# Norms with split output: scaled tiles held in PSUM, two to a bank in three banks, rounded and subtracted from there

## The chip, the cores and the metric
The kernel runs on one core of a Trainium2 chip. Its engines run side by side and meet only at semaphores: TensorE (PE in the profile, PEld its weight loads), VectorE (DVE), ScalarE (ACT), GpSimd (POOL), and SyncE (SP), which issues most transfers. Measured is the device time of one execution in microseconds; less is better.

## The reference, cut to what matters
Two networks of two layers each, over 256 tokens of 1024 features (and 256 context tokens in the first). Everything that the change touches is a norm whose output is multiplied with weights:

```python
def _rmsnorm(h, g):
    y = h32 * lax.rsqrt(jnp.mean(h32 * h32, axis=-1, keepdims=True) + NORM_EPS)
    return (y * g.astype(jnp.float32)).astype(h.dtype)

def _modnorm(h, g, shift, scale):
    return _rmsnorm(h, g) * (1.0 + scale) + shift

def _ffn_half(h, g, shift, scale, gate, w_in, w_out):
    a, b = jnp.split(_modnorm(h, g, shift, scale) @ w_in, 2, axis=-1)
    ...
        u = rmsnorm(x, ln1_w[l])
        proj = u @ w_in[l]
        ...
        x = x + peer_ffn(rmsnorm(x, ln2_w[l]), peer_wq[l], ...)
    return rmsnorm(x, lnf_w)
```

The products need more accuracy than one fp32r factor carries, so each factor is split into a rounded part and the rest, and each product is three matmuls.

## The kernel before
Features lie on the partitions (KD = 8 groups of 128), tokens on the free axis. `x` holds 512 tokens (256 of the sequence, 256 of the context) in the first network and 256 in the second. The program is a list of stages; every stage writes out by hand what each engine does, in order, and an engine goes through its stages without a scheduler.

Weights come as 528 blocks of 1 MB through a ring of four. For each block ScalarE writes a rounded copy (line 232, two halves) and GpSimd the rest (line 260, `leave_rest`: ring minus rounded, two halves, one instruction of 128x1024 each, both inputs in SBUF). `rounded` has two buffers, so the copies of a stage's first two blocks are made ahead, during the norm before it (`lead`), and GpSimd's four instructions for them run then too. TensorE waits for `rest_done` of each half of a block and multiplies in `product` (lines 244 to 246).

`Norm` (line 449 on): ScalarE squares x, TensorE sums over the partitions, VectorE keeps the sum (line 540), TensorE spreads it, ScalarE takes the root (line 495), VectorE the reciprocal (line 542), which stands as `rstd` in a PSUM bank. Then come the tiles of 128x256: 16 in a norm of 512 tokens, 8 in one of 256. For tile i, VectorE scales: x times gain times rstd into `u` in SBUF (line 558, counted in `scaled`); ScalarE adds the shift and rounds `u` into `parts[0]` (line 507, `input_rounded`); VectorE takes `u` plus shift minus the rounded part into `parts[1]` (line 551 in `rest_of`, `input_split`). VectorE's order is three scalings, then remainder and scaling in turn, the remainder two tiles behind. TensorE's `input_tile(k)` waits for the tiles of feature group k: two in a norm of 512 tokens, one in a norm of 256.

Nine norms split their output. In the order of the program: N1 to N3 before `FeedForwardIn` with 512 tokens, N4 before `Retention` (512), N5 before `FeedForwardIn` (256), N6 and N8 (`second_norm`) before `ProjectIn`, N7 and N9 (`expert_norm`) before `PeerRoute`. `FeedForwardIn` and `ProjectIn` take each feature group k of the first half through both halves of blocks 0 and 1 before the next k, which is three products (nine matmuls) with the first three halves and then one that needs GpSimd's fourth instruction. `PeerRoute` takes the two halves of block 0 only, six matmuls per group. `Retention` starts with one half of block 0, three matmuls per group. Norms without split output (one before `Fourier`, two in the second network) leave `u` in SBUF.

Of the kernel before, what the change touches and what calls it, by code (L numbers as in the profile page):

```python
# [10 lines left out]
ACT = mybir.ActivationFunctionType  # L11
# [5 lines left out]
N = 256  # L17
KD = D // P
# [51 lines left out]
def columns(table, name, layer=0, width=None):  # L70
    a, b = VEC[name]
    if width is None:
        return table[:, a:b]
    return table[:, a + layer * width:a + (layer + 1) * width]


class Signals:


    def __init__(self, nc, ctx):  # L80
        self.nc, self.ctx, self.sems, self.total = nc, ctx, {}, {}
# [98 lines left out]
class Stage:  # L180
# [54 lines left out]
    def lead(self, act, blocks=ROUNDED):  # L235

        for j in range(self.led, blocks):
            self.round(act, j)
        self.led = max(self.led, blocks)
# [26 lines left out]
    def act(self, act, link):  # L266
        pass

    def dve(self, dve, link):
        pass  # L270
# [178 lines left out]
class Norm(Stage):  # L449
# [5 lines left out]
    TILE = 32  # L455

    def __init__(self, chip, out, sq, small, tokens, bank, mod=None, gain=None, parts=None, kept=None, tables=None, mods=None,
                 lead=None):
        super().__init__(chip)
        self.kept, self.tables = kept, tables  # L460
        self.t, self.mod, self.gain = tokens, mod, gain
        self.mods, self.first_mods = mods, lead
        self.u, self.sq, self.parts = out, sq, parts
        self.part, self.rt = small
        self.rstd = chip.ps[:, bank, 0:tokens]
        self.squared = chip.signals("squared", 4)
        self.summed = chip.signals("squares_summed", 1)
        self.part_kept = chip.signals("square_sums_kept", 1)
        self.mean = chip.signals("mean_square_ready", 1)
        self.root = chip.signals("root_ready", 1)  # L470
        self.tiles = [(d, s) for d in range(KD) for s in range(tokens // N)]
        self.scaled = chip.signals("scaled", len(self.tiles))
        self.rounded = chip.signals("input_rounded", len(self.tiles) if parts else 0)
        self.input_split = chip.signals("input_split", len(self.tiles) if parts else 0)

    def act(self, act, link):
        c, nc = self.chip, self.nc
        early = isinstance(self.before, (Project, PeerExperts))
        if not early:
            act.wait_ge(self.chip.stage_done, self.index)  # L480
        if self.first_mods:
            lead = self.first_mods
            act.wait_ge(lead.padded.sem, lead.padded.at(1))
            v = columns(c.vec, "cond").rearrange("p (k s) -> p k s", s=2)
            nc.scalar.activation(lead.cond[:, :, 0:2], v, ACT.Silu).then_inc(lead.silu.sem, 1)
            act.wait_ge(c.x_loaded, 16)
        for d in range(0, KD, 2):
            if early:
                act.wait_ge(self.before.x_ready.sem, self.before.x_ready.at(d + 2))
            nc.scalar.activation(self.sq[:, d:d + 2, :], c.x[:, d:d + 2, 0:self.t], ACT.Square)\  # L490
                .then_inc(self.squared.sem, 1)
        if self.next is not None and not self.first_mods:
            self.next.lead(act, 1)
        act.wait_ge(self.mean.sem, self.mean.at(1))
        nc.scalar.activation(self.rt, c.ps[:, 1, 0:self.t], ACT.Sqrt, bias=columns(c.vec, "eps"), scale=1.0 / (D * self.TILE))\
            .then_inc(self.root.sem, 1)
        if self.next is not None:
            self.next.lead(act)
        if self.first_mods:
            self.first_mods.keep_rows(act, 0)  # L500
        if self.parts or self.mod is not None:
            for i, (d, s) in enumerate(self.tiles):
                cols = slice(s * N, (s + 1) * N)
                bias = self.mods[:, 3 * self.mod, d, s:s + 1] if self.mod is not None else 0.0
                act.wait_ge(self.scaled.sem, self.scaled.at(i + 1))
                to = self.parts[0][:, d, cols] if self.parts else self.u[:, d, cols]
                last = nc.scalar.activation(to, self.u[:, d, cols], ACT.Identity, bias=bias)
                if self.parts:
                    last.then_inc(self.rounded.sem, 1)
            if not self.parts:  # L510
                last.then_inc(self.chip.stage_done, 1)
        if self.tables:
            self.tables.issue(act)
# [18 lines left out]
    def dve(self, dve, link):  # L532
        c, nc = self.chip, self.nc
        if self.first_mods:
            nc.vector.memset(self.first_mods.cond, 0.0).then_inc(self.first_mods.padded.sem, 1)
        dve.wait_ge(self.chip.stage_done, self.index)
        for tiles, kept in self.kept or ():
            nc.vector.tensor_copy(kept, c.x[:, tiles, 0:self.t])
        dve.wait_ge(self.summed.sem, self.summed.at(1))
        nc.vector.tensor_copy(self.part, c.ps[:, 0, 0:self.t]).then_inc(self.part_kept.sem, 1)  # L540
        dve.wait_ge(self.root.sem, self.root.at(1))
        link(nc.vector.reciprocal(self.rstd, self.rt))
        if self.first_mods:
            self.first_mods.add(dve, link, 0)

        def rest_of(i):
            d, s = self.tiles[i]
            cols = slice(s * N, (s + 1) * N)
            shift = self.mods[:, 3 * self.mod, d, s:s + 1] if self.mod is not None else 0.0
            dve.wait_ge(self.rounded.sem, self.rounded.at(i + 1))  # L550
            nc.vector.scalar_tensor_tensor(self.parts[1][:, d, cols], self.u[:, d, cols], shift,  # L551
                                           self.parts[0].bitcast(F32)[:, d, cols], ALU.add, ALU.subtract)\
                .then_inc(self.input_split.sem, 1)

        for i, (d, s) in enumerate(self.tiles):
            cols = slice(s * N, (s + 1) * N)
            gain = self.gain[:, d:d + 1] if self.mod is None else self.mods[:, 3 * self.mod + 1, d, s:s + 1]
            last = nc.vector.scalar_tensor_tensor(self.u[:, d, cols], c.x[:, d, cols], gain, self.rstd[:, cols],
                                                  ALU.mult, ALU.mult)
            last.then_inc(self.scaled.sem, 1)  # L560
            if self.parts and i >= 2:
                rest_of(i - 2)
        if self.parts:
            rest_of(len(self.tiles) - 2)
            rest_of(len(self.tiles) - 1)
            dve.wait_ge(self.input_split.sem, self.input_split.at(len(self.tiles)))
            dve.sem_inc(c.stage_done, 1)
        elif self.mod is None:
            dve.wait_ge(self.scaled.sem, self.scaled.at(len(self.tiles)))
            dve.sem_inc(self.chip.stage_done, 1)  # L570
# [590 lines left out]
B_U = 56 * N  # L1161
B_SQ = B_U + KD * N
# [36 lines left out]
def second_input(chip):  # L1199

    return chip.parts_at(B_SQ, KD, N), chip.parts_at(B_U, KD, N)
# [1021 lines left out]
G_SQ = 0  # L2223
# [3 lines left out]
def expert_input(chip):  # L2227

    return chip.x_parts[:, :, 0:N], chip.x_parts[:, :, N:]


def kept_input(chip):

    most = KD - 1
    mods = chip.all_mods[:].rearrange("p l a d s -> p (l a d s)")[:, 0:N].rearrange("p (d n) -> p d n", d=1)
    return [(slice(0, most), chip.at(G_KEPT, most, N)), (slice(most, KD), mods)]
# [447 lines left out]

def second_norm(chip, gain, split=False, tables=None):
    small = [chip.at(B_SMALL + i * N, N) for i in range(2)]
    return Norm(chip, chip.at(B_U, KD, N), chip.at(B_SQ, KD, N), small, N, 5, gain=gain, parts=second_input(chip) if split else None, tables=tables)


def expert_norm(chip, gain):  # L2690
    small = [chip.at(G_SMALL + i * N, N) for i in range(2)]
    return Norm(chip, chip.x[:, :, N:], chip.at(G_SQ, KD, N), small, N, 2, gain=gain, parts=expert_input(chip), kept=kept_input(chip))


def second_network(chip, start):
# [336 lines left out]
```

## Time and profile before

| | us |
|---|---|
| median of 3 runs | 4960.34 (4957.78 to 4962.18) |
| the profiled execution | 4957.67 |
| its span | 4955.9 |
| TensorE busy | 4523.0 (91%) |
| GpSimd busy | 2803.8 (57%) |
| ScalarE busy | 1760.5 (36%) |
| VectorE busy | 1591.1 (32%) |

The span is the stretch between the first and the last record of the core. The timeline counts microseconds from its start, and gives each instruction its start and its own duration; instructions of one engine can overlap a little, so the distance between two starts can be less than a duration. In square brackets stands how long the engine was idle before, and what released it. The granted clock is TensorE's, 1.00 for 2.4 GHz and 0.50 for 1.2 GHz.

### The profile page before, as it was taken

The numbers are of one execution on the slowest core, as the hardware profiler recorded it, in microseconds if no ns is written. First come the engines' busy times: TensorE is split into PE (matmuls) and PEld (weight loads), VectorE is DVE, ScalarE is ACT, GpSimd is POOL, SyncE is SP. The second block draws the span as 40 slices with busy tenths as digits, with TensorE's granted clock in tenths as the row PEclk, the third lists the DMA queues.
The fourth block names the chain that finished last, engine by engine and source line by source line (L and its number), as shares of the span: only waits on it lengthen the run. The fifth ranks groups of instructions, "written<-read, shape, count | busy, mean of one in ns | idle before, by whom it ended". The sixth has DMA issues, their size and how long they took to land.

```text
span 4955.9 us, 72697 instructions
## 1 busy us (share of the span) xinstructions
PE 4523.0 (91%) x29978; PEld 4068.8 (82%) x29978; DVE 1591.1 (32%) x3005; ACT 1760.5 (36%) x2705; POOL 2803.8 (57%) x1354
## 2 busy tenths in 40 slices
PE   8998999999989898998867999999998866999999
PEld 5777777787878797977866999999976865999998
DVE  2211211121023332444678111112444668111112
ACT  3223322232133243441233444444441233444444
POOL 3342333444345276830467888887740457888887
PEclk9999999999999999978888999999987888999999
DMA  6623264222223144430130555554430130454544
GB/s 263 237 92 87 110 238 178 94 87 100 92 96 119 69 157 160 164 110 1 52 111 7 180 184 180 185 179 175 179 127 1 52 111 1 179 185 179 185 179 151
DMA packets 94371, 648.49 MB, mean 131 GB/s; under 512 B 9824, under 2 KB 16224, under 8 KB 16608
## 3 DMA queue, kind: packets, MB, share of 16 engines
q1 hardware_dynamic: 87120, 633.21, 35.0%
q10 hardware_dynamic: 7056, 12.49, 1.1%
q8 instruction: 146, 2.39, 0.2%
q14 instruction: 49, 0.40, 0.0%
HBM read 641.46 MB, written 4.19 MB: 130 GB/s over the span
## 4 chain that ended last, share of the span: by engine, by line
PE 83%; DVE 12%; ACT 2%; issue 1%; POOL 1%; DMA 1%; SPq 0%; DVEq 0%; ACTq 0%; POOLq 0%
PE ps L244 23%; PE ps L245 23%; PE ps L246 23%; PE ps L2511 3%; PE ps L399 1%; PE ps L1407 1%; PE ps L1438 1%; DVE arena L2073 1%; DVE x L728 1%; PE ps L1760 1%; PE ps L1807 1%; PE ps L970 1%; DMA arena<-in_mod_weights 1%; PE ps L1419 1%; ACT rounded L232 1%
## 5 line engine op out<-in xcount | busy, mean ns | idle before, releaser
L260 POOL TENSOR_TENSOR ring_rest<-ring,rounded 128x1024 fp32r<-128x1024 f32 x1032 | 2509.4, 2455 | 1625.3 <-ACT rounded L232 1356.9
L244 PE MATMUL ps<-part,rounded 128*128 128x256 f32 (+1 forms) x5760 | 1838.7, 319 | 107.5 <-DVE part L551 47.5
L245 PE MATMUL ps<-part,rounded 128*128 128x256 f32 (+1 forms) x5760 | 1826.6, 317 | 0.0
L246 PE MATMUL ps<-part,ring_rest 128*128 128x256 f32 (+1 forms) x5760 | 1824.9, 317 | 0.0
L244 PEld LDWEIGHTS ps<-part,rounded 128*128 128x128 f32 x5760 | 1111.7, 193 | 212.8 <-DVE part L551 44.2
L246 PEld LDWEIGHTS ps<-part,ring_rest 128*128 128x128 f32 x5760 | 1111.1, 193 | 68.7
L245 PEld LDWEIGHTS ps<-part,rounded 128*128 128x128 f32 x5760 | 1112.0, 193 | 66.6
L232 ACT ACTIVATE rounded<-ring 128x1024 fp32r<-128x1024 f32 x528 | 527.5, 1050 | 697.9 <-PE ps L246 692.1
L244 PE MATMUL ps<-x_parts,rounded 128*128 128x256 f32 x2304 | 656.0, 285 | 11.6 <-DVE x_parts L551 10.2
L2633 ACT ACTIVATE rounded<-ring 128x1024 fp32r<-128x1024 f32 x504 | 531.6, 1055 | 375.4 <-DMA ring<-in_weights 368.3
L245 PE MATMUL ps<-x_parts,rounded 128*128 128x256 f32 x2304 | 654.0, 284 | 0.0
L246 PE MATMUL ps<-x_parts,ring_rest 128*128 128x256 f32 x2304 | 653.9, 284 | 0.0
L244 PEld LDWEIGHTS ps<-x_parts,rounded 128*128 128x128 f32 x2304 | 444.4, 193 | 13.4 <-DVE x_parts L551 11.6
L245 PEld LDWEIGHTS ps<-x_parts,rounded 128*128 128x128 f32 x2304 | 444.5, 193 | 0.0
L246 PEld LDWEIGHTS ps<-x_parts,ring_rest 128*128 128x128 f32 x2304 | 444.4, 193 | 0.0
L2663 DVE TENSOR_TENSOR ps<-ps,arena 128x256 f32<-128x256 f32 x256 | 160.1, 626 | 677.6 <-ACT ps L2612 677.6
L2666 DVE TENSOR_TENSOR part<-ps,part 128x256 fp32r<-128x256 f32 x256 | 108.8, 425 | 522.3 <-ACT part L2618 522.3
L647 ACT ACTIVATE arena<-ps 128x512 f32<-128x512 f32 (+1 forms) x88 | 47.9, 544 | 617.8 <-PE ps L246 617.8
L2612 ACT ACTIVATE ps<-ps 128x256 f32<-128x256 f32 x256 | 94.2, 368 | 411.2 <-PE ps L246 411.2
L661 DVE TENSOR_TENSOR part<-ps,arena 128x512 f32<-128x512 f32 (+1 forms) x88 | 55.0, 625 | 561.9 <-ACT arena L647 561.9
L728 DVE SCALAR_TENSOR_TENSOR x<-ps,mods,x 128x256 f32<-128x256 f32 x80 | 31.9, 475 | 511.6 <-PE ps L246 511.6
L664 DVE TENSOR_TENSOR part<-part,part 128x512 fp32r<-128x512 f32 (+1 forms) x88 | 129.6, 1473 | 142.5 <-ACT part L651 142.5
(325 smaller groups left out, 4169.4 us busy)
## 6 DMA issues: line engine op xcount, KB each, us to landing
ring<-in_weights SPq DMA_DIRECT2D x528, 1024.0 KB, 4.8
arena<-in_mod_weights SPq DMA_DIRECT2D x72, 1024.0 KB, 7.8
arena<-bias_scratch ACTq DMA_DIRECT2D x2, 2048.0 KB, 11.2
bias_scratch<-arena ACTq DMA_DIRECT2D x1, 3072.0 KB, 32.1
x<-in_x SPq DMA_DIRECT2D x1, 2048.0 KB, 9.8
arena<-in_keys ACTq DMA_DIRECT2D x2, 1024.0 KB, 5.2
arena<-in_cst SPq DMA_DIRECT2D x1, 1216.0 KB, 28.6
arena<-in_expo ACTq DMA_DIRECT2D x1, 1024.0 KB, 4.8
```

The lines of the kernel that those rows point to most:

```text
L232: self.nc.scalar.activation(c.rounded[:, s % ROUNDED, half], c.ring[:, slot, half], ACT.Copy)\
L244: mm(out, w[0], a[0], start=start, stop=False)
L245: mm(out, w[0], a[1], start=False, stop=False)
L246: return mm(out, w[1], a[0], start=False, stop=stop)
L260: eng.tensor_tensor(c.ring_rest[:, slot, half], c.ring[:, slot, half], c.rounded[:, (self.s0 + r) % ROUNDED, half].bitcast(F32), ALU.subtr ...
L664: v.tensor_tensor(self.parts[1][:, j, :], self.h[:, j, :], self.parts[0].bitcast(F32)[:, j, :], ALU.subtract)\
L728: last = self.nc.vector.scalar_tensor_tensor(c.x[:, m, cols], c.ps[:, m, cols], gate, c.x[:, m, cols], ALU.mult, ALU.add)
L2511: last = self.nc.tensor.matmul(self.chip.ps[:, n % self.BANKS, i * P:(i + 1) * P], self.hot[:, n % self.BUFS, 0, i], self.hot[:, n % self. ...
L2612: copy(self.hidden(r), c.ps[:, r % 2, 0:N], ACT.Gelu).then_inc(self.gelu_ready.sem, 1)
L2633: self.nc.scalar.activation(c.rounded[:, (self.s0 + r) % ROUNDED, half], c.ring[:, f % RING, half], ACT.Copy)\
L2663: v.tensor_tensor(gelu, gelu, self.gates[:, :, bass.ds(b, 1)].rearrange("p t a -> p (t a)"), ALU.mult)\
L2666: v.tensor_tensor(self.parts[1][:, r % 2, :], gelu, self.parts[0].bitcast(F32)[:, r % 2, :], ALU.subtract)\
```

## The change
In norms with split output, the scaled tile no longer goes to `u` in SBUF but to PSUM. `scaled_tile(i)` gives its place: `group` tiles share a bank, and the banks are taken in turn from `slots`. The norms of the first network and `second_norm` put two tiles in a bank and use three banks (4, 5, 6, or 2, 3, 4); `expert_norm` puts one tile in a bank and uses four. ScalarE starts on a tile when all scaled tiles of its bank are written, VectorE starts on the remainders when all tiles of the bank are rounded, and a bank is written again when its remainders are taken. Norms without split output are as before.

```diff
@@ class Norm
-                 lead=None):
+                 lead=None, group=2, slots=(4, 5, 6)):
         super().__init__(chip)
+        self.group, self.slots = group, slots
...
+    def scaled_tile(self, i):
+
+        d, s = self.tiles[i]
+        if not self.parts:
+            return self.u[:, d, s * N:(s + 1) * N]
+        n, at = divmod(i, self.group)
+        return self.chip.ps[:, self.slots[n % len(self.slots)], at * N:(at + 1) * N]
+
+    def group_end(self, i):
+
+        return i // self.group * self.group + self.group if self.parts else i + 1
...
-                act.wait_ge(self.scaled.sem, self.scaled.at(i + 1))
+                act.wait_ge(self.scaled.sem, self.scaled.at(self.group_end(i)))
                 to = self.parts[0][:, d, cols] if self.parts else self.u[:, d, cols]
-                last = nc.scalar.activation(to, self.u[:, d, cols], ACT.Identity, bias=bias)
+                last = nc.scalar.activation(to, self.scaled_tile(i), ACT.Identity, bias=bias)
...
-            dve.wait_ge(self.rounded.sem, self.rounded.at(i + 1))
-            nc.vector.scalar_tensor_tensor(self.parts[1][:, d, cols], self.u[:, d, cols], shift,
+            dve.wait_ge(self.rounded.sem, self.rounded.at(self.group_end(i)))
+            nc.vector.scalar_tensor_tensor(self.parts[1][:, d, cols], self.scaled_tile(i), shift,
                                            self.parts[0].bitcast(F32)[:, d, cols], ALU.add, ALU.subtract)\
...
+        lag = (len(self.slots) - 2) * self.group
...
-            last = nc.vector.scalar_tensor_tensor(self.u[:, d, cols], c.x[:, d, cols], gain, self.rstd[:, cols],
+            reused = i - len(self.slots) * self.group
+            if self.parts and reused >= 0:
+                dve.wait_ge(self.input_split.sem, self.input_split.at(self.group_end(reused)))
+            last = nc.vector.scalar_tensor_tensor(self.scaled_tile(i), c.x[:, d, cols], gain, self.rstd[:, cols],
                                                   ALU.mult, ALU.mult)
...
-            if self.parts and i >= 2:
-                rest_of(i - 2)
+            if self.parts and i + 1 == self.group_end(i) and i >= lag:
+                for j in range(i + 1 - self.group - lag, i + 1 - lag):
+                    rest_of(j)
         if self.parts:
-            rest_of(len(self.tiles) - 2)
-            rest_of(len(self.tiles) - 1)
+            for j in range(len(self.tiles) - lag, len(self.tiles)):
+                rest_of(j)
@@ second_norm, expert_norm
+                slots=(2, 3, 4))
+                group=1, slots=(4, 5, 6, 7))
```

VectorE's queue in the first norm (N1), before: behind the modulation's additions it takes three scalings, then remainder (`part1_59<-arena_53,mods_57,part0_58`) and scaling in turn. In brackets stand the semaphores that a row waits for.

```order
6 L440 TENSOR_TENSOR mods_57<-mods_57,vec_55 128x16 [waits dve_link]
7 L558 SCALAR_TENSOR_TENSOR arena_53<-x_51,mods_57,ps 128x256 [waits dve_link]
8 L558 SCALAR_TENSOR_TENSOR arena_53<-x_51,mods_57,ps 128x256 x2
9 L551 SCALAR_TENSOR_TENSOR part1_59<-arena_53,mods_57,part0_58 128x256 [waits input_rounded]
10 L558 SCALAR_TENSOR_TENSOR arena_53<-x_51,mods_57,ps 128x256
11 L551 SCALAR_TENSOR_TENSOR part1_59<-arena_53,mods_57,part0_58 128x256 [waits input_rounded]
```

The same place after the change, where lines 558 and 551 are lines 575 and 564:

```order
6 L440 TENSOR_TENSOR mods_57<-mods_57,vec_55 128x16 [waits dve_link]
7 L575 SCALAR_TENSOR_TENSOR ps<-x_51,mods_57,ps 128x256 [waits dve_link]
8 L575 SCALAR_TENSOR_TENSOR ps<-x_51,mods_57,ps 128x256 x3
9 L564 SCALAR_TENSOR_TENSOR part1_59<-ps,mods_57,part0_58 128x256 [waits input_rounded] x2
10 L575 SCALAR_TENSOR_TENSOR ps<-x_51,mods_57,ps 128x256 x2
11 L564 SCALAR_TENSOR_TENSOR part1_59<-ps,mods_57,part0_58 128x256 [waits input_rounded] x2
12 L575 SCALAR_TENSOR_TENSOR ps<-x_51,mods_57,ps 128x256 [waits input_split] x2
```

Four scalings now stand ahead of the first remainder, then two and two in turn, and from the seventh tile on a scaling also waits for remainders.

VectorE's queue in the first expert norm (N7), before: behind the reciprocal come three scalings, which write over x, and then remainder and scaling in turn.

```order
835 L542 RECIPROCAL ps<-arena_53 128x256 [waits root_ready]
836 L558 SCALAR_TENSOR_TENSOR x_51<-x_51,vec_55,ps 128x256 [waits dve_link]
837 L558 SCALAR_TENSOR_TENSOR x_51<-x_51,vec_55,ps 128x256 x2
838 L551 SCALAR_TENSOR_TENSOR x_parts_52<-x_51,x_parts_52 128x256 [waits input_rounded]
839 L558 SCALAR_TENSOR_TENSOR x_51<-x_51,vec_55,ps 128x256
840 L551 SCALAR_TENSOR_TENSOR x_parts_52<-x_51,x_parts_52 128x256 [waits input_rounded]
```

The same place after the change:

```order
767 L555 RECIPROCAL ps<-arena_53 128x256 [waits root_ready]
768 L575 SCALAR_TENSOR_TENSOR ps<-x_51,vec_55,ps 128x256 [waits dve_link]
769 L575 SCALAR_TENSOR_TENSOR ps<-x_51,vec_55,ps 128x256 x2
770 L564 SCALAR_TENSOR_TENSOR x_parts_52<-ps,x_parts_52 128x256 [waits input_rounded]
771 L575 SCALAR_TENSOR_TENSOR ps<-x_51,vec_55,ps 128x256
772 L564 SCALAR_TENSOR_TENSOR x_parts_52<-ps,x_parts_52 128x256 [waits input_rounded]
773 L575 SCALAR_TENSOR_TENSOR ps<-x_51,vec_55,ps 128x256 [waits input_split]
```

The order stays, the tiles go through PSUM, and from the fifth tile on a scaling waits for remainders.

## Rows read from the trace of the kernel before

**Rows 1.** The page's chain of work that ended last, shares of the span.

```profile
PE 83%; DVE 12%; ACT 2%; issue 1%; POOL 1%; DMA 1%; SPq 0%; DVEq 0%; ACTq 0%; POOLq 0%
```

**Rows 2.** Lines of VectorE: instructions, min/median/max in ns, first and last start.

```profile
L551 DVE SCALAR_TENSOR_TENSOR part<-arena,mods,part x72: 468/473/2187, 41.7 to 1743.2; 128x256 fp32r<-128x256 f32 x72
L551 DVE SCALAR_TENSOR_TENSOR x_parts<-x,x_parts x16: 409/410/2195, 2507.2 to 4004.9; 128x256 fp32r<-128x256 f32 x16
L558 DVE SCALAR_TENSOR_TENSOR arena<-x,mods,ps x88: 464/473/482, 40.6 to 1742.0; 128x256 f32<-128x256 f32 x88
L664 DVE TENSOR_TENSOR part<-part,part x88: 425/1528/2617, 65.6 to 1874.2; 128x512 fp32r<-128x512 f32 x66, 128x256 fp32r<-128x256 f32 x22
L661 DVE TENSOR_TENSOR part<-ps,arena x88: 410/691/693, 63.3 to 1873.3; 128x512 f32<-128x512 f32 x66, 128x256 f32<-128x256 f32 x22
```

**Rows 3.** Timeline, N1: start us, us, instruction, count, idle before and releaser.

```profile
40.56 1.26 DVE L558 SCALAR_TENSOR_TENSOR arena<-x,mods,ps 128x256 f32<-128x256 f32 x3
41.08 1.31 ACT L507 ACTIVATE part<-arena,mods 128x256 fp32r<-128x256 f32 x3 [2.51 <-DVE arena L558]
...
43.06 0.80 PE L244 MATMUL ps<-part,rounded 128*128 128x512 f32 x1 [3.36 <-DVE part L551]
```

**Rows 4.** Timeline, N2, VectorE, GpSimd and TensorE.

```profile
554.37 9.26 POOL L260 TENSOR_TENSOR ring_rest<-ring,rounded 128x1024 fp32r<-128x1024 f32 x4 [19.59 <-ACT rounded L232]
...
560.59 1.26 DVE L558 SCALAR_TENSOR_TENSOR arena<-x,mods,ps 128x256 f32<-128x256 f32 x3
561.77 2.15 DVE L551 SCALAR_TENSOR_TENSOR part<-arena,mods,part 128x256 fp32r<-128x256 f32 x1
...
564.76 0.80 PE L244 MATMUL ps<-part,rounded 128*128 128x512 f32 x1 [8.32 <-DVE part L551]
```

**Rows 5.** Timeline, N4, VectorE and TensorE.

```profile
1370.71 2.07 DVE L551 SCALAR_TENSOR_TENSOR part<-arena,mods,part 128x256 fp32r<-128x256 f32 x1
...
1383.88 0.57 PE L244 MATMUL ps<-part,rounded 128*128 128x256 f32 x1
```

**Rows 6.** Timeline, N5, GpSimd and TensorE.

```profile
1730.54 9.66 POOL L260 TENSOR_TENSOR ring_rest<-ring,rounded 128x1024 fp32r<-128x1024 f32 x4 [8.03 <-ACT rounded L232]
...
1740.26 0.58 PE L244 MATMUL ps<-part,rounded 128*128 128x256 f32 x1 [1.49 <-POOL ring_rest L260]
```

**Rows 7.** Timeline, N6, GpSimd, VectorE and TensorE.

```profile
1957.12 9.47 POOL L260 TENSOR_TENSOR ring_rest<-ring,rounded 128x1024 fp32r<-128x1024 f32 x4 [19.17 <-ACT rounded L232]
...
1962.55 1.81 DVE L551 SCALAR_TENSOR_TENSOR part<-arena,part 128x256 fp32r<-128x256 f32 x1
...
1964.42 0.58 PE L244 MATMUL ps<-part,rounded 128*128 128x256 f32 x1 [5.39 <-DVE part L551]
```

**Rows 8.** Stretches of N6: busy by engine (count), granted clock, DMA share, GB/s.

```profile
core 0: us, PE busy (x) PEld busy (x) DVE busy (x) ACT busy (x) POOL busy (x), PEclk, DMA share, GB/s
1964.00:1968.00 4.00, 3.58 (x15) 3.35 (x16) 4.00 (x7) 0.83 (x2) 2.59 (x2) 0.50 0.00 0
1968.00:1985.00 17.00, 16.18 (x135) 15.98 (x135) 2.46 (x7) 6.48 (x12) 8.68 (x4) 1.00 0.75 276
```

**Rows 9.** Timeline, N7, VectorE and TensorE.

```profile
2507.18 0.65 DVE L551 SCALAR_TENSOR_TENSOR x_parts<-x,x_parts 128x256 fp32r<-128x256 f32 x1
...
2507.89 0.58 PE L244 MATMUL ps<-x_parts,rounded 128*128 128x256 f32 x1 [4.23 <-DVE x_parts L551]
2508.15 2.19 DVE L551 SCALAR_TENSOR_TENSOR x_parts<-x,x_parts 128x256 fp32r<-128x256 f32 x1
2510.40 0.58 PE L244 MATMUL ps<-x_parts,rounded 128*128 128x256 f32 x1 [0.86 <-DVE x_parts L551]
...
2514.19 0.28 PE L246 MATMUL ps<-x_parts,ring_rest 128*128 128x256 f32 x1
```

**Rows 10.** Two lines of VectorE that touch PSUM: min/median/max in ns.

```profile
L728 DVE SCALAR_TENSOR_TENSOR x<-ps,mods,x x80: 473/474/485, 439.6 to 1943.8; 128x256 f32<-128x256 f32 x80
L2663 DVE TENSOR_TENSOR ps<-ps,arena x256: 604/626/644, 2717.4 to 4937.3; 128x256 f32<-128x256 f32 x128
```

More of the change, by code:

```diff
@@ L2686, in second_norm @@
     small = [chip.at(B_SMALL + i * N, N) for i in range(2)]
-    return Norm(chip, chip.at(B_U, KD, N), chip.at(B_SQ, KD, N), small, N, 5, gain=gain, parts=second_input(chip) if split else None, tables=tables)
+    return Norm(chip, chip.at(B_U, KD, N), chip.at(B_SQ, KD, N), small, N, 5, gain=gain, parts=second_input(chip) if split else None, tables=tables,
+                slots=(2, 3, 4))
 def expert_norm(chip, gain):
     small = [chip.at(G_SMALL + i * N, N) for i in range(2)]
-    return Norm(chip, chip.x[:, :, N:], chip.at(G_SQ, KD, N), small, N, 2, gain=gain, parts=expert_input(chip), kept=kept_input(chip))
+    return Norm(chip, chip.x[:, :, N:], chip.at(G_SQ, KD, N), small, N, 2, gain=gain, parts=expert_input(chip), kept=kept_input(chip),
+                group=1, slots=(4, 5, 6, 7))
 def second_network(chip, start):
```

## The prediction
> **What bounds the kernel now.** I read the page's chain of work first, then the groups by line with their spread, then the timeline around each of the nine norms that split their output. TensorE is 83% of the chain and VectorE 12% [rows 1]: a norm matters only through the moment at which TensorE can start on its output, or, where VectorE feeds TensorE tile by tile, through VectorE's whole run. Call the scaling instruction (line 558) S and the remainder (line 551) R. Line 551 has a median of 473 ns and a maximum of 2187 ns, line 558 never passes 482 ns [rows 2]. The same contrast stands in the feed-forward stage, where GpSimd works all the time: the remainder that reads two SBUF tensors (line 664) goes from 425 to 2617 ns, the product that reads one from PSUM and one from SBUF (line 661) stays at 693 ns or less [rows 2]. The timeline shows what the long ones wait for: in the second norm GpSimd's four instructions run from 554.37 to 563.63, R of tile 0 starts at 561.77 and ends at 563.92, just behind them, and TensorE starts at 564.76 [rows 4]. So each norm but the first loses 1.6 us of VectorE time or more, in the instructions on which TensorE's start hangs. In the first norm R is never held up, S and R follow each other every 0.39 us, and TensorE starts 2.50 us after the first S (40.56 to 43.06) [rows 3].
>
> **The change, part by part.**
> S writes PSUM instead of SBUF. No row has this instruction. Nearest below: S as it is, 473 ns [rows 2]. Nearest above: line 2663, which writes 256 columns to PSUM in 626 ns [rows 10], but reads its second input with a stride. I take 473, because reading PSUM costs nothing (next edit) and S already reads PSUM.
> R reads its first input from PSUM. The same form is in the trace: line 728, scalar_tensor_tensor from PSUM with a mods scalar, has a median of 474 ns, R now 473 [rows 2, 10]. Price zero, and by line 661 the stall goes too.
> The Trainium skill (page "VectorE: DVE Perf Modes", section on the TRN2 errata) has a rule against this change: a VectorE instruction with a PSUM source pays 62 cycles more than one with SBUF sources. At its 0.96 GHz that would be an estimated 65 ns for each R, and the sum below would come out near -4.5 us in place of -6.1; rows 2 and 10 show 1 ns.
> ScalarE's rounding reads PSUM: at most today's 0.51 us, started every 0.40 [rows 3], and off the path in the steady run.
> Order and waits: in the seven norms by pairs, VectorE now runs S0 S1 S2 S3 R0 R1 S4 S5 R2 R3, and ScalarE starts tile 0 only when S1 is through. S1 ends 0.86 us after the first S starts; rounding of tiles 0 and 1 takes 0.05 + 0.40 + 0.51; R0 can start 0.04 later, at 1.86. Its place in VectorE's queue is at 1.57, so VectorE waits 0.3 us, with all its later S queued behind. R1 ends at 1.86 + 0.39 + 0.48 = 2.73 and TensorE starts at 2.78, against 2.50 without a stall. The last pair meets the same 0.3, because no S stands between it and its rounding. The new wait of S on its bank's last reader (from tile 6 on) asks for R's that stand one pair of S earlier in the same queue: nothing. The two expert norms keep the old order with four banks.
> Now norm by norm; N1 to N9 in the order of the program.
> N1 (512 tokens, no collision): +0.3.
> N2: TensorE at 560.59 + 2.78 = 563.37 instead of 564.76 [rows 4]: -1.4. GpSimd's last remainder ends at 563.63, but is wanted only after nine products at the low clock, some 3.9 us later. After the start TensorE takes longer per tile pair than VectorE, so the rest follows rigidly. N3 has the same pattern: -1.4.
> N4 (retention): TensorE does only three products for each pair and waits for VectorE each time, so the whole run counts. The stalled R took 2.07 in place of 0.47 [rows 5]: -1.6, and +0.6 for the two waits of the pairs: -1.0, read at 1383.88, where the last pair is ready.
> N5 (256 tokens): the last wait is for GpSimd, not VectorE: 1740.26 [rows 6]. GpSimd's four instructions take 9.66 us there and 9.26 in N2 [rows 4, 6], since two R got in between. Without them: -0.4.
> N7 and N9 (expert): TensorE starts at 2507.89, pauses for the R that took 2.19 us, and goes on at 2510.40; the clock rises at 2514.19 [rows 9]. Without the pause: R0 from 2507.18, 0.41 us [rows 2], TensorE from 2507.65 without a break, since its six products a tile take 1.3 us at the low clock (15 products in 3.58 us and less than that back to back [rows 8]), and VectorE's two instructions at most 0.47 + 0.41. That is 2.75 us earlier than the restart; six products already done before the pause are then still to do, at 0.12 each (135 in 16.18 us [rows 8]), 0.7. With the same low-clock stretch behind the start: -2.0 each. What waits next is VectorE's ranking behind these products, so the shift is kept.
> N6 and N8 (second_norm before ProjectIn): here I expect a loss. TensorE starts at 1964.42 and goes on nearly without a pause, because when it needs GpSimd's fourth result (1966.59) it has just done its nine products [rows 7]. The granted clock is 0.50 up to 1968 and 1.00 after [rows 8]. After the change R0, which today is 1.81 us long from 1962.55 on, stands one S (0.39) later, waits 0.2 for the pair and takes 0.41: TensorE starts near 1963.6, its nine products are through at 1965.5, and the fourth remainder comes at 1957.12 + 9.26 = 1966.38, 0.2 earlier. TensorE pauses 0.9 us, as long as in N7, where the clock rose 3.8 us after the restart and 6.3 after the first start [rows 9]. If the pause counts, the low clock lasts some 2.2 us longer behind the restart, at half speed +1.1, less 0.2: +0.9 each. If it doesn't: -0.2 each. I take +0.9, the row of N7 being the nearest.
> Sum: +0.3 - 1.4 - 1.4 - 1.0 - 0.4 + 2 x 0.9 - 2 x 2.0 = -6.1 us. Against the profiled execution, 4957.7 us (span 4955.9), this gives 4951.6. That execution lies 2.7 us under the median of the timed runs, so against the median of 4960.3: 4954.2 us.
>
> **Rivals.**
> A, the gain is larger: the pauses of N6 and N8 cost nothing (-8.3 in all), and collisions of VectorE with GpSimd further down, in stages that VectorE bounds, fall out better too. For it: line 664's spread of 425 to 2617 ns shows that a collision depends on the phase of two streams, and all phases behind N7 and N9 move. One collision less on the path is worth up to 2.1 us. Two less: some 4949, about -11.
> B, the change doesn't do what it says, or the earlier starts are given back: R still stalls with one SBUF input, or the stages behind wait for something that doesn't move, such as a weight block. Then only the waits of the pairs are left in N1 and N4, +0.6: 4961. Against the first: line 661's maximum of 693 [rows 2]. Against the second: behind all nine norms the weights' transfers start on TensorE's own progress.
> C, slower: writing PSUM is dear. S takes 626 ns as line 2663 does, and successive instructions that write and read a bank don't overlap, so S takes a step of 0.63 and R 0.475 where both take 0.39 today: 0.32 us more a tile. Starts move by four S and two R, 1.1 us: N1 +1.4, N2 and N3 -0.3 each; N4 has all 16 tiles on the path, -1.0 + 5.1 = +4.1; N5 -0.4; N6 and N8 then start too late to pause, 0; N7 and N9 -1.2 each. Sum +2.1: 4962.4. It turns to a loss from about 0.25 us more per tile. For it: 626 is the only row of this size that writes PSUM from a tensor_tensor. Against: the stride of its input, and 473 against 474 on the read side.
>
> **How the numbers follow.** The forecast, -6 with either answer on the clock in N6 and N8, gets 0.60; A 0.20; B 0.11; C 0.05; collisions further down that fall out worse, over +10 us, 0.04. A measurement of this kernel tells about 0.2% (9.9 us) from no change, so the faster verdict needs A: 0.20 faster, 0.75 within, 0.05 slower. The range runs from two collisions less and a little (4947) to C's end (4962), and leaves out about 0.2.
>
> **What would show it right or wrong.** The remainder of the norm should read about 474 ns (411 to 424 in the norms without mods) with no instance over 0.5 us; any at 2 us means B. S should read 473: C from 626. TensorE's first product should come 2.8 us after the first S in N1, N2 and N3; in N7 and N9 there should be no pause between the first and the second tile; in N6 and N8 a pause of about 0.9 us before the fourth product, and the clock's rise after it decides between +0.9 and -0.2. GpSimd's four instructions should take 9.26 us in N5, N6 and N8. The prediction would be wrong if stages far from the norms change length by more than 2 us each: the sum would then be made there and not in the norms.

## Result and profile after

| | median us | lowest to highest | runs |
|---|---|---|---|
| before | 4959.30 | 4957.78 to 4962.18 | 6 |
| after | 4941.15 | 4939.03 to 4941.64 | 6 |

The ratio is 0.9961, 95% interval 0.9951 to 0.9971: 18.2 us (0.4%) faster, three times the 6.1 us of the forecast and outside its range. The profiled execution took 4941.26 us, with a span of 4939.4.

In the norms the profile shows what was forecast. The lines of VectorE in the changed kernel, with minimum, median and maximum in ns (line 564 was 551, line 575 was 558):

```profile
L564 DVE SCALAR_TENSOR_TENSOR part<-ps,mods,part x72: 473/477/484, 43.3 to 1740.6; 128x256 fp32r<-128x256 f32 x72
L564 DVE SCALAR_TENSOR_TENSOR part<-ps,part x16: 415/416/425, 1962.9 to 3450.5; 128x256 fp32r<-128x256 f32 x16
L575 DVE SCALAR_TENSOR_TENSOR ps<-x,mods,ps x72: 477/481/490, 41.5 to 1738.8; 128x256 f32<-128x256 f32 x72
```

The maximum of 2187 ns [rows 2] is 484 now: no remainder waits for GpSimd any more. In N2 (compare [rows 4]) the timeline reads:

```profile
559.40 6.96 POOL L260 TENSOR_TENSOR ring_rest<-ring,rounded 128x1024 fp32r<-128x1024 f32 x3
...
563.32 1.66 DVE L575 SCALAR_TENSOR_TENSOR ps<-x,mods,ps 128x256 f32<-128x256 f32 x4
...
565.11 0.88 DVE L564 SCALAR_TENSOR_TENSOR part<-ps,mods,part 128x256 fp32r<-128x256 f32 x2
...
566.04 0.79 PE L244 MATMUL ps<-part,rounded 128*128 128x512 f32 x1 [6.87 <-DVE part L564]
```

Two remainders take 0.88 us in the middle of GpSimd's work, and TensorE starts 2.72 us after the first scaling (4.17 before). In N6 (compare [rows 7] and [rows 8]):

```profile
1957.02 9.32 POOL L260 TENSOR_TENSOR ring_rest<-ring,rounded 128x1024 fp32r<-128x1024 f32 x4 [19.17 <-ACT rounded L232]
...
1961.27 1.66 DVE L575 SCALAR_TENSOR_TENSOR ps<-x,vec,ps 128x256 f32<-128x256 f32 x4
...
1963.36 0.58 PE L244 MATMUL ps<-part,rounded 128*128 128x256 f32 x1 [4.42 <-DVE part L564]
...
1966.39 0.58 PE L244 MATMUL ps<-part,rounded 128*128 128x256 f32 x1 [0.74 <-POOL ring_rest L260]
```

and its stretches, with the granted clock in the third column from the end:

```profile
1963.30:1971.30 8.00, 7.20 (x32) 6.91 (x33) 3.98 (x11) 1.65 (x6) 3.04 (x2) 0.50 0.55 175
1971.30:1985.00 13.70, 12.88 (x107) 12.68 (x107) 0.00 (x0) 5.10 (x8) 7.37 (x4) 1.00 0.68 240
```

TensorE starts earlier, pauses 0.74 us for GpSimd, and the clock (0.50 is 1.2 GHz, 1.00 is 2.4) rises at 1971.3 where it rose at 1968. In N7 there is no pause left (compare [rows 9]): TensorE starts at 2497.06 and is busy without a break to the rise of the clock (columns: length, TensorE busy and its matmuls, granted clock, DMA share, GB/s).

```profile
2497.10:2500.30 3.20, 3.20 (x15) 0.50 0.00 0
```

The rest of the gain lies where no norm is: in Attention of the second network's first layer. VectorE passes one pair of instructions there in both kernels. Before:

```profile
2171.03 0.35 DVE L1525 COPY arena<-ps 64x15 f32<-64x15 f32 x2
...
2223.04 1.58 DVE L1548 TENSOR_SCALAR arena<-arena 128x4 f32<-128x4 f32 x1
```

After:

```profile
2172.40 0.35 DVE L1543 COPY arena<-ps 64x15 f32<-64x15 f32 x2
...
2214.05 1.58 DVE L1566 TENSOR_SCALAR arena<-arena 128x4 f32<-128x4 f32 x1
```

52.0 us became 41.7, for the same instructions. TensorE's clock in three stretches of it, first before, then after (the same columns):

```profile
2175.00:2195.00 20.00, 20.00 (x67) 0.50 0.00 0
2204.00:2214.00 10.00, 10.00 (x24) 0.50 0.01 2
2223.00:2230.00 7.00, 6.03 (x33) 1.00 0.00 0
```

```profile
2175.00:2195.00 20.00, 20.00 (x70) 0.50 0.00 0
2204.00:2214.00 10.00, 10.00 (x46) 1.00 0.00 0
2223.00:2230.00 7.00, 7.00 (x29) 1.00 0.01 2
```

Narrow stretches date the changes: the clock is low from 2166.0 to 2217.2 before (51 us) and from 2165.9 to 2196.6 after (31 us). The fall came 0.14 us earlier. The work around it moved both ways: VectorE's copies came 1.37 us later, but TensorE's last product ahead of the fall ended 1.17 us earlier (at 2164.42, before at 2165.59). The rows on both sides of the fall, before and then after:

```profile
2165.00:2165.80 0.80, 0.59 (x9) 1.00 0.70 297
2166.10:2167.00 0.90, 0.00 (x0) 0.50 0.99 419
```

```profile
2165.00:2165.80 0.80, 0.00 (x0) 1.00 0.99 420
2166.10:2167.00 0.90, 0.00 (x0) 0.50 1.05 428
```

So the copies come 5.0 us behind the fall before, and 6.5 us behind it after. That distance is what the experiments turn on.

The clocks part ways even earlier. Behind the last product of `ProjectIn` TensorE is idle for 1.67 us in both kernels. In the kernel before, the clock falls 1.0 us after its restart, for 6.8 us from 2142.1. In the changed kernel, where the restart comes 2.2 us later, it does not fall. The rows, before and then after:

```profile
2141.11 1.49 PE L1668 MATMUL ps<-arena,ring 64*128 64x256 f32 x5 [1.67 <-ACT arena L1838]
2143.50:2148.50 5.00, 5.00 (x14) 0.50 0.02 5
```

```profile
2143.27 1.31 PE L1686 MATMUL ps<-arena,ring 64*128 64x256 f32 x5 [1.67 <-ACT arena L1856]
2143.50:2148.50 5.00, 5.00 (x26) 1.00 0.44 185
```

That is how TensorE, 2.2 us late here, comes to be 1.2 us early at the fall near 2166, while VectorE's copies gain only 0.8 us.

### The profile page after: what moved, and what is told of

Read it like the earlier page. It is cut to its first block, busy times and chain, and to the rows that moved or that the text cites. A ratio compares the mean times of both kernels' runs of the same rounds, so it can differ in the third digit from the quotient of the medians.

```text
span 4939.4 us, 72697 instructions
## 1 busy us (share of the span) xinstructions
PE 4507.5 (91%) x29978; PEld 4059.0 (82%) x29978; DVE 1574.3 (32%) x3005; ACT 1752.6 (35%) x2705; POOL 2803.5 (57%) x1354
## 4 chain that ended last, share of the span: by engine, by line
PE 83%; DVE 12%; ACT 2%; issue 1%; POOL 1%; DMA 1%; SPq 0%; DVEq 0%; ACTq 0%; POOLq 0%
PE ps L244 23%; PE ps L245 23%; PE ps L246 23%; PE ps L2529 3%; PE ps L399 1%; PE ps L1425 1%; PE ps L1456 1%; POOL ring_rest L260 1%; DVE arena L2091 1%; DVE x L746 1%; PE ps L1778 1%; PE ps L1825 1%; PE ps L988 1%; DMA arena<-in_mod_weights 1%; PE ps L1831 1%
## 5 line engine op out<-in xcount | busy, mean ns | idle before, releaser
L2177 POOL TENSOR_TENSOR part<-arena,part 128x1024 fp32r<-128x1024 f32 x6 | 14.4, 2402 | 284.2 <-ACT part L2157 284.2
```

## Experiments

Two theories. **C (clock):** the norms give what was forecast, and the other 10 to 12 us come from where TensorE's clock rises in Attention, which depends on where the stage lies against the clock's steps; any edit that moves it as far does the same. **P (path):** Attention is faster because of the new norms themselves.

The table collects the profiled executions. "Lag" is the distance from the fall of the clock near 2166 us to the copies above. "Pair" is the time from the copies to the TENSOR_SCALAR instruction of 1.58 us (in two of the kernels it stands in the trace with 1.57). "Low" is the length of the low stretch or stretches there. "N2 to N5", "N6" and "Attention" are how much VectorE's delay against the kernel before grows over the parts that lie there at 440 to 1957, 1957 to 2171 and 2171 to 2397 us of the kernel before (same instruction in both traces).

| kernel | median us | lag | pair | low | N2 to N5 | N6 | Attention |
|---|---|---|---|---|---|---|---|
| before | 4959.3 to 4961.5 | 5.0 | 52.0 | 51 | | | |
| after | 4941.2 | 6.5 | 41.7 | 31 | -2.8 | +1.5 | -11.7 |
| e1 before, extra copy | 4956.8 | 3.7 | 41.4 | 27 + 14 | +0.4 | +0.9 | -5.4 |
| e2 after, extra copy | 4947.5 | 3.6 | 41.4 | 27 + 14 | -3.0 | +0.7 | -5.3 |
| e3 expert norms only | 4950.5 | 5.1 | 52.0 | 51 | +0.7 | 0.0 | 0.0 |
| e4 one tile a group | 4939.6 | 6.5 | 41.7 | 31 | -3.4 | +1.5 | -11.7 |
| e5 pairs, but in SBUF | 4961.5 | 5.1 | 52.0 | 51 | -2.7 | -0.1 | +2.6 |
| e6 second norms only | 4950.8 | 6.5 | 41.7 | 31 | +0.4 | +1.5 | -11.6 |
| e7 first network only | 4957.8 | 5.1 | 52.0 | 51 | -2.9 | 0.0 | 0.0 |
| e8 e4 with old second norms | 4948.3 | 5.1 | 52.0 | 51 | -3.5 | 0.0 | +2.5 |
| e9 before, 19 idle products | 4950.0 | 6.5 | 41.7 | 31 | +0.4 | +1.5 | -11.6 |
| e10 after, 9 idle products | 4955.1 | 5.0 | 52.0 | 51 | -2.7 | +3.3 | +0.1 |
| e11 after, 22 in layer 1 | 4944.2 | 6.5 | 41.7 | 31 | -2.6 | +1.4 | -11.6 |

For e1 and e2 the extra copy lies just ahead of 1957 and isn't in the column N6. In the five kernels with 31 us (after, e4, e6, e9, e11) the short low stretch near 2142 us is missing; in the eight others it is there. Its absence gives VectorE 0.8 us back, so the +1.5 of N6 is 2.3 us lost by 2140 us (after, e4, e6), less 0.8.

**e1, e2: a delay and nothing else.** In each of the two kernels:

```diff
 class Replace(Stage):
+        link(self.nc.vector.tensor_copy(self.chip.x[:, :, 0:N], self.chip.at(B_U, KD, N)))
         self.nc.vector.tensor_copy(self.chip.x[:, :, 0:N], self.chip.at(B_U, KD, N)).then_inc(self.chip.stage_done, 1)
```

> The kernel before, with the one VectorE copy of the stage Replace (1.23 us, between the first network's final norm and the sixth norm) issued twice, so that everything behind it comes about 1.3 us later and nothing else is changed. Theory C (clock): the change's norms are worth about 4.5 us, and the other 10 us that it gained lie in Attention of the second network's layer 0, where the granted clock of TensorE rises at 2196.6 us in place of 2217.2 us, because the stage begins about 1.3 us later against that clock's steps. Then this kernel, which only does more, gets the early rise too: about 10 us less and 1.3 more, 4950.5 us. Theory P (path): the gain in Attention comes out of the new norms themselves (fewer meetings of VectorE and GpSimd, or another order of ready signals), so that a delay only costs: 4960.6 us, with the low stretch of the clock in Attention still 51 us long.

> The changed kernel with the same extra copy in Replace, 1.3 us more on the path and nothing else. Theory P: 4941.2 + 1.3 = 4942.5 us, the low stretch of the clock in Attention still 31 us. Theory C: the place of the rise hangs on where the stage lies, and this run says how wide the good place is: 4942.5 us if the rise stays early, about 4952 if it falls back to 51 us of low clock, and anything of the kind if layer 1 moves too.

e1 measured 4956.78 us (ratio 0.9993, 0.9984 to 1.0002), e2 4947.52 (0.9973, 0.9962 to 0.9984, against before). The clock in e1:

```profile
2175.00:2195.00 20.00, 18.77 (x74) 0.50 0.01 4
2204.00:2214.00 10.00, 10.00 (x42) 1.00 0.01 2
2223.00:2230.00 7.00, 7.00 (x17) 0.50 0.00 1
```

The first rise comes early without any new norm, and the pair takes 41.4 us in place of 52.0: P falls for this place. But a second low stretch of 14 us follows and gives 6 us back, in both kernels. So e1 was 6.3 us above what C wrote down: there are not two cases but at least three (lags of 5.0, 6.5 and 3.7 us), and the delay overshot. 1.3 us of copying costs the changed kernel 6.4 us.

**e3, e6, e7: one kind of norm at a time.** `Norm` keeps both forms; `slots=None` selects the old one:

```diff
-        if not self.parts:
+        if not self.parts or not self.banked:
             return self.u[:, d, s * N:(s + 1) * N]
...
-                group=1, slots=(4, 5, 6, 7))
+                group=1, slots=None)
```

> Only the two norms before PeerRoute put their scaled tiles in PSUM; the other seven stand as before in SBUF with the remainder one tile after another. Theory C: the two norms give 4.2 us (2.1 us each, as both traces showed them) and Attention of layer 0, which lies ahead of the first of them, runs as before with 51 us of low clock: 4955.1 us. Attention of layer 1 lies 2 us earlier than before and may come out otherwise. Theory P: the same for layer 0, since its norm is unchanged; but then layer 1 must stay at 27 us of low clock, as it did in both kernels.

> Only the two second norms (before ProjectIn) have the new form, the rest as before. Prices them: in the changed kernel N6 stood at +1.5 to +2.3 us (TensorE pauses 0.74 us and the low clock lasts longer) and N8 at -0.4. By the norms alone 4959.9 + 1 to + 2 = 4961 to 4962 us. By the theory of the clock, the entry of Attention in layer 0 lies 1.4 us later than before, as in the changed kernel, and the stretch of low clock in it can come out 10 us of time shorter: 4951 us. If the time is 4961 and the low stretch still 51 us long, then it was not the lateness of the entry that shortened it.

> Only the five norms of the first network have the new form. Expected by the norms: N1 0 to +1, N2 -1.4 to 0, N3 -0.8 to -1.4, N4 -1.5, N5 -0.5, together -2.5 to -5, so 4955 to 4957.5 us, and Attention of layer 0 is entered that much earlier. By the theory of the clock the stretch of low clock there may be 51 us or shorter; a theory by which the form of the second norm (N6) makes Attention faster expects 51 us.

e6 measured 4950.84 us (0.9979, 0.9970 to 0.9989): two norms that by themselves cost 1.5 us give 9 us, all of it in Attention, with the lag at 6.5 and 31 us of low clock. e7 measured 4957.83 (0.9995, 0.9986 to 1.0004), with 51 us of low clock, as did e3. So it is the form of N6 alone, of all nine, that changes Attention of layer 0. This is also what P says; e9 and e10 decide. e3 measured 4950.53 (0.9982, 0.9973 to 0.9991), 4.6 below the 4955.1 expected: each expert norm gave 2.2 us, and the part from 3660 to 3990 us, Attention and Rwkv of layer 1, another 4.1, where the low stretch of 14 us that both kernels have behind the first one was missing.

What surprised me: the five kernels with the old N6 and nothing else moved between it and Attention (before, e3, e5, e7, e8) reach the copies at 2167.8 to 2175.4 us, 7.6 us apart, and all have a lag of 5.0 to 5.1. The three with the new N6 (after, e4, e6) reach them at 2170.9 to 2175.9, and all have 6.5. The falls moved with them, from 2162.8 to 2170.4 us in the first five. A shift that comes from further ahead does not reach Attention as a change of lag; a change in N6 does. Why it doesn't was not tested.

**e5: the order without PSUM.**

```diff
     def scaled_tile(self, i):
-        if not self.parts:
-            return self.u[:, d, s * N:(s + 1) * N]
-        n, at = divmod(i, self.group)
-        return self.chip.ps[:, self.slots[n % len(self.slots)], at * N:(at + 1) * N]
+        return self.u[:, d, s * N:(s + 1) * N]
```

> The changed kernel's order and waits (pairs of tiles, two remainders behind four scalings), but the scaled tiles stand in SBUF as before. It tells the two halves of the change apart. Theory S (the source removes the stalls): the remainder reads two SBUF tensors again, so instances up to about 2 us stand beside GpSimd's work in all nine norms, and the two expert norms, whose order is that of before, lose their 2.1 us gain: in the norms nothing is won, 4959.9 us and up to 10 us either way from the clock. Theory G (the grouping removes them): the remainder reads 480 ns or less in the seven norms with pairs, and these keep their share of the gain, about 2 us or more less than before at the entry of the second network.

It measured 4961.47 us (1.0000, 0.9991 to 1.0009). The remainder (line 561 here):

```profile
L561 DVE SCALAR_TENSOR_TENSOR part<-arena,mods,part x72: 472/476/2585, 44.6 to 1748.4; 128x256 fp32r<-128x256 f32 x72
L561 DVE SCALAR_TENSOR_TENSOR part<-arena,part x16: 411/417/2595, 1964.1 to 3470.8; 128x256 fp32r<-128x256 f32 x16
```

The stalls are back at up to 2.6 us, so the PSUM source takes them away, not the grouping. Up to N5 it falls back 0.5 us from 440 us on, as the kernels with the old norms do: the grouping alone gains nothing. The -2.7 of the table arises behind N5, from 1730 to 1945 us, where the low clock is 10 us long in place of 14 + 3; and the +2.6 where a stretch of 34 us became 38 and one of 3 us came in ahead of it. Both are again the clock, in a kernel whose norms gain nothing.

**e4, e8: groups of one tile.** e4:

```diff
-                 lead=None, group=2, slots=(4, 5, 6)):
+                 lead=None, group=1, slots=(4, 5, 6)):
```

e8 is e4 with `slots=None` in `second_norm`.

> The changed kernel with one tile to a bank in the seven norms that had two (order S S R S R ... in place of S S S S R R S S R R ...), three banks as before. The first remainder is then the third instruction of VectorE and not the fifth, so TensorE's first product comes about 1.9 us after the first scaling where it came at 2.72: 0.8 us earlier. Where TensorE bounds the stage behind (N5, N6, N8 after their start) that is worth up to 0.8 us each, where VectorE does (512 tokens) nothing: 1 to 3 us less by the norms alone, 4939 us, both theories. Theory C says that the clock may take or give 10 us beside that, which only the granted clock of Attention can tell: 4929 to 4952 us.

> Group of one in the five norms of the first network, the expert norms as changed, and the two second norms in their old form. If N6 really costs 1.5 to 2.3 us by its pause and the longer low clock, this kernel is 1.5 to 2 us below the one with a group of one everywhere (4939.6 us), so 4937.8 us, as long as Attention of layer 0 keeps its short stretch of low clock. If that goes back to 51 us: 4948 us.

e4 measured 4939.59 us (0.9959, 0.9945 to 0.9972), e8 4948.28 (0.9972, 0.9962 to 0.9982). N2 in e4:

```profile
562.38 0.88 DVE L575 SCALAR_TENSOR_TENSOR ps<-x,mods,ps 128x256 f32<-128x256 f32 x2
...
563.42 0.48 DVE L564 SCALAR_TENSOR_TENSOR part<-ps,mods,part 128x256 fp32r<-128x256 f32 x1 [0.15 <-ACT part L520]
...
564.74 0.80 PE L244 MATMUL ps<-part,rounded 128*128 128x512 f32 x1 [6.51 <-DVE part L564]
```

TensorE starts 2.36 us after the first scaling, not 1.9: it needs both tiles of a feature group, and I had counted one. Still, in N1, where the kernels with pairs fall back 1.8 us on the mean (below), e4 and e8 gain 0.1 and 0.3, and N2 to N5 give 0.6 and 0.7 more: some 2.6 us in all. Not all of it is the order's merit: in N1 the low clock lasts 20 us in both, where it lasts 24 us in the changed kernel. e4 is the fastest of all by its median, but its 1.6 us to the changed kernel are no more than the runs scatter. e8 took the second of the two ways written down: without the new N6 the low stretch is 51 us again. One of its nine runs took 4937.12 us, the others 4945.6 to 4949.5; only one was profiled, so that this one had the short stretch is a guess from its distance.

**e9, e10: TensorE held up by a chosen time.** No norm and no VectorE instruction is touched; idle products stand ahead of block 20 of `ProjectIn` in layer 0, at the high clock:

```diff
             pe.wait_ge(c.rest_done[0], self.split_count(j))
+            if j == 20 and self.layer == 0:
+                for _ in range(19):
+                    self.nc.tensor.matmul(ps[:, self.bank(j, 0), 0:N], whi[:, 0, :], self.u[0][:, 0, :], start=True, stop=True)
             if j in TOKEN_BLOCKS:
```

> The kernel before, with 19 idle products of TensorE (0.12 us each at the high clock, 2.27 us in all, their result overwritten) ahead of block 20 of ProjectIn in layer 0, behind the low clock of N6. No norm is touched. The changed kernel stood 2.3 us later than before at this place (measured from where the clock steps), and from there to the end of Attention it was 12.5 us quicker. Theory C (the place against the clock's steps decides): the same here, the low stretch in Attention 31 us in place of 51, and 4959.9 + 2.3 - 12.5 = 4949.7 us. Theory P (something in the form of N6 itself, its buffers or its order, makes Attention faster): 4962.2 us with 51 us of low clock.

> The changed kernel with 9 idle products of TensorE at the same place, 1.08 us of work. By the places of the clock's steps in both traces that puts Attention of layer 0 back to where the kernel before enters it. Theory C: the low stretch is 51 us again, and 1.1 us of work costs 1.1 + 12.5 = 13.6 us: 4954.8 us. Theory P: 4942.2 us.

e9 measured 4949.99 us (0.9975, 0.9966 to 0.9984), for 4949.7 expected; e10 4955.13 (0.9987, 0.9978 to 0.9996), for 4954.8. The clock in e9, the kernel before with 2.3 us more to do:

```profile
2175.00:2195.00 20.00, 19.03 (x74) 0.50 0.00 1
2204.00:2214.00 10.00, 10.00 (x42) 1.00 0.00 0
2223.00:2230.00 7.00, 7.00 (x23) 1.00 0.01 2
```

and in e10, the changed kernel with 1.1 us more:

```profile
2175.00:2195.00 20.00, 18.88 (x74) 0.50 0.00 0
2204.00:2214.00 10.00, 10.00 (x30) 0.50 0.01 2
2223.00:2230.00 7.00, 6.03 (x34) 1.00 0.00 0
```

The old norms get the short stretch, the new ones the long. This decides for C: the short stretch comes without N6's new buffers and order, and the long one in spite of them. What matters is how late N6 lets TensorE run against the clock: e9's 2.3 us are what the new N6 costs by 2140 us, and the short low stretch near 2142 is missing in e9 and back in e10.

**e11: the same lever in layer 1.** The same insertion in the changed kernel, with 22 products and `self.layer == 1`.

> The changed kernel with 22 idle products (2.63 us) ahead of block 20 of ProjectIn in layer 1. In layer 1 both kernels show a low stretch of 27 us and a second one of 14 us, the pattern that the delayed kernels show in layer 0, where it cost 6.3 us more than the pattern of the changed kernel. Theory C: worked out from the places of the steps, 2.6 us later here gives that better pattern in layer 1 too: a low stretch of 31 us and no second one, + 2.6 - 0.8 - 6.3 = -4.5, so 4936.7 us although work was added. Theory P: 4943.8 us.

It measured 4944.25 us (0.9965, 0.9951 to 0.9979), 3.1 above the changed kernel. The clock in layer 1 of the changed kernel, then of e11:

```profile
3655.00:3675.00 20.00, 19.59 (x75) 0.50 0.00 0
3684.00:3694.00 10.00, 10.00 (x42) 1.00 0.00 0
3700.00:3708.00 8.00, 8.00 (x21) 0.50 0.00 0
```

```profile
3655.00:3675.00 20.00, 15.44 (x66) 0.50 0.01 5
3684.00:3694.00 10.00, 10.00 (x47) 1.00 0.00 0
3700.00:3708.00 8.00, 7.03 (x36) 1.00 0.01 3
```

The stretch behind the rise stays at the high clock, as expected, and from 3660 to 3760 us e11 wins 6.2 us, for 6.3 expected. From 3760 to 3990 it loses 6.8, where the changed kernel gains 0.6: two later low stretches are 34 and 38 us long in place of 31 and 34, and there are more short ones. Here C was right on the first stretch and wrong on the time, because I took what comes behind it as rigid, the mistake of the prediction once more.

## Why the prediction was wrong

**The direction and the mechanism in the norms were right.** The differences are taken against kernels with the old norms too, since the one profiled execution of before runs ahead of all of them (e1, e3, e6 and e9 fall back 0.4 to 0.7 us in N2 to N5):

| | forecast | measured | from |
|---|---|---|---|
| N1 | +0.3 | +0.5 | from 40 to 440 us after, e2, e7, e10 and e11 fall back 1.3 to 2.2 us, mean 1.8; with the old N1 e1, e3, e6 and e9 do by 1.1 to 1.8, mean 1.3 |
| N2 to N5 | -4.2 | -3.3 | -2.8 and -2.9 in after and e7, less +0.4 |
| N6, to 2171 us | +0.9 | +1.5 | after, e4, e6 |
| N7, N9 | -2.0 each | -2.2 each | after, e3, e8 |
| N8 | +0.9 | -0.1 | -0.1 in e6 and -0.4 in after, 0.0 to -0.3 in kernels with the old N8 |
| sum | -6.1 | -5.8 | |
| Attention and Rwkv, layer 0 | not in the sum | -11.7 | after, e4, e6; -11.6 in e9 |

Together -17.5 us, for 18.2 between the medians. The row of N1 is mostly the clock as well: with 24 us of low clock there the new form falls back 1.9 us on the mean (after, e7, e10, e11) and the old 1.8 (e3), with 17 us the new 1.3 (e2) and the old 1.1 to 1.3 (e1, e6, e9). Like against like that is +0.1 for the norm.

**The price of PSUM was right.** Writing it costs the scaling 8 ns at the median (481 in place of 473, [rows 2]), and reading it costs the remainder 4 (477 in place of 473); rival C asked for 626. The rule of the Trainium skill weighed in the prediction (page "VectorE: DVE Perf Modes", TRN2 errata) would have put the remainder at an estimated 538 ns. It reads 477: the trace doesn't agree for this instruction. ScalarE's rounding even became shorter.

**The waits of the pairs were right.** TensorE starts 2.72 us after the first scaling in N1, N2 and N3, for 2.78 forecast.

**The step that failed is "the rest follows rigidly"** (with N2), and "so the shift is kept" (with N7). For work on TensorE behind a norm I let every shift pass to the end unchanged. In N6 I did reckon with the clock, and got its sign and order: a pause, a later rise, a loss. I then took that loss as the end of it. In fact the loss, 2.3 us by the end of `ProjectIn`, moved what follows against the clock's steps: a low stretch of 6.8 us near 2142 went away, and in Attention the next rise came 20.5 us earlier. At half speed 20.5 us of low clock are worth 10.2 us, and the pair of rows shows 10.4. The prediction named this as its failure ("if stages far from the norms change length by more than 2 us each") but gave it no chance of its own: rival A looked for such effects in VectorE's collisions, which is not where they came from, and its 4949 us was still 8 us short.

**N6 and N8 were mis-sized in opposite directions.** N6 costs 1.4 us up to 2000 us in place of 0.9: the rise comes 3.3 us later (forecast 2.2). Another 0.9 us follow at 2047, where the next low stretch, too, ends 3.3 us later (2049.8 in place of 2046.5). The 1.6 us or more that the prediction lets each norm but the first lose to a stalled remainder are too much here as well: it took 1.81 us [rows 7] in place of 0.41 [rows 2], which is 1.4. N8 has the same form and a pause of 0.50 us, but its clock rises 3.0 us after the restart (3449.7 to 3452.7), in N6 4.9 us after it (1966.4 to 1971.3), and so nothing is lost.

What stays open: why the chip raises the clock at one lag and not at the other. The profile counts TensorE as busy without a break from its restart to the rise in both (24.87 us of 24.87 before, up to 2196.6, and 23.50 of 23.50 after), but the ends of its matmuls are modelled. And e8's single run at 4937.12 shows that the lag isn't wholly the kernel's.

## What to carry to other kernels

Where the granted clock steps between two levels, read it for every stage behind the edit, not only for the stage edited: a microsecond moved can be worth ten, of either sign. Before crediting a gain to an edit, see how much lies in the stages that it touches; if most lies elsewhere, put a pure delay of about the same size into the old kernel (idle products or a repeated copy), which helps to tell placement from merit. The size and the place count: 1.3 us of copying ahead of N6 gave a third pattern (e1), and only 2.3 us behind it gave that of the change (e9). Of this change 6 us are earned by taking VectorE's remainders out of GpSimd's way and should last; 12 us are placement, which 1.1 us of work added between N6 and Attention took back whole (e10).

## What was not expected of the hardware

- An idle time of TensorE of the same 1.67 us (between `ProjectIn` and Attention, layer 0) is followed by a fall of its clock in eight kernels, and by none in five. The changed kernel is one of the five: TensorE restarts there at 2143.27 in place of 2141.11, while the fall near 2166 stays within 0.14 us (2166.02 and 2165.88).
- Lags of 5.0 to 5.1, 6.5 and 3.6 to 3.7 us from the fall near 2166 to the same instruction gave 51, 31 and 27 + 14 us of low clock, in thirteen profiled kernels without an exception. Accumulated shifts of up to 7.6 us from further ahead moved the fall along and left the lag as it was; a delay that arose in or behind N6 did not.
- 2.3 us of idle products made the old kernel 9 to 12 us faster (4949.99 us against 4959.3 to 4961.5), and 1.1 us made the new one 14 us slower (4955.13 us).
- ScalarE rounds a tile faster out of PSUM than out of SBUF; before, the same line read 492/508/513:

```profile
L520 ACT ACTIVATE part<-ps,mods x72: 465/474/477, 42.4 to 1739.7; 128x256 fp32r<-128x256 f32 x72
```
